# Weight granules of a decoder trunk loaded in pairs: one transfer of 2 MB for two neighbours, ring of ten places

## What was changed

From `w_cq` on, two granules that lie behind one another in the same weight come with one `dma_start`, of 128 partitions by two rows; the second granule of a pair issues nothing. The last six granules still come alone. The wait for a free place and the wait for an earlier landing are now counted from the pair's second granule, while the numbers of `on_the_way` are unchanged. The ring has ten places instead of eleven, and its places are shifted by one so that no pair wraps around its end. Both granules of a pair share one semaphore, so TensorE can begin on neither before all 2 MB have landed.

```diff
--- before.py
+++ after.py
@@ -55,7 +55,8 @@
 LEVELS = 5
 DISTANCES = SEQ + OWN
 DMA = 16
-RING = 11
+RING = 10
+SHIFT = 1
 SPARE = 3
 GRANULE = D
 
@@ -78,6 +79,7 @@
 G_DOWN = (G_GU[1] + 2 * DC, G_GU[2] + 2 * DC, G_GU[2] + 2 * DC + TILES * 4)
 G_END = G_DOWN[2] + TILES * 3
 SPARE_AT = G_AV
+SINGLES = 6
 FILLERS = 3
 FILLED = range(G_END - 24, G_END - 2)
 
@@ -283,6 +285,24 @@
         ring_order = [g for g in range(G_END) if g not in aside]
         ring_at = {g: n for n, g in enumerate(ring_order)}
 
+        neighbours = {}
+        for name, first in (("w_cq", G_CQ), ("w_ck", G_CK), ("w_cv", G_CV), ("w_co", G_CO)):
+            neighbours.update({first + i: d[name][i:i + 2] for i in range(0, DC, 2)})
+        for s in range(3):
+            rows_of = d["w_gu"][s] if s < 2 else d["w_gu_last"]
+            neighbours.update({G_GU[s] + i: rows_of[i:i + 2] for i in range(0, 2 * DC, 2)})
+            at, count = FF_AT[s] // P * TILES, FF_STEPS[s] // P * TILES
+            neighbours.update({G_DOWN[s] + i: d["w_down"][at + i:at + i + 2] for i in range(0, count, 2)
+                               if G_DOWN[s] + i < G_END - SINGLES})
+        landing, turns = {}, [0] * RING
+        for n, g in enumerate(ring_order):
+            if g - 1 in neighbours:
+                landing[g] = landing[g - 1]
+                continue
+            assert g not in neighbours or (n + SHIFT) % RING + 1 < RING
+            turns[(n + SHIFT) % RING] += 1
+            landing[g] = ((n + SHIFT) % RING, DMA * turns[(n + SHIFT) % RING])
+
         @block.sync
         def _(sp):
             for t in range(KT):
@@ -308,19 +328,28 @@
                 if g in aside:
                     continue
                 n = ring_at[g]
-                if n >= RING:
-
-                    sp.wait_ge(granule_used, ring_order[n - RING] + 1)
+                if g - 1 in neighbours:
+                    continue
+                last = n + 1 if g in neighbours else n
+                if last >= RING:
+
+                    sp.wait_ge(granule_used, ring_order[last - RING] + 1)
                 if n >= RING > on_the_way(g):
 
-                    at, turn = (n - on_the_way(g)) % RING, (n - on_the_way(g)) // RING
-                    sp.wait_ge(granule_landed[at], DMA * (turn + 1))
+                    at, count = landing[ring_order[last - on_the_way(g)]]
+                    sp.wait_ge(granule_landed[at], count)
+                if g in neighbours:
+
+                    width = source.shape[-1]
+                    sp.dma_start(ring[:, (n + SHIFT) % RING:(n + SHIFT) % RING + 2, 0:width],
+                                 neighbours[g].rearrange("h p n -> p h n")).then_inc(granule_landed[(n + SHIFT) % RING], DMA)
+                    continue
                 if g < G_END - 1:
-                    sp.dma_start(ring[:, n % RING, 0:source.shape[-1]], source).then_inc(granule_landed[n % RING], DMA)
+                    sp.dma_start(ring[:, (n + SHIFT) % RING, 0:source.shape[-1]], source).then_inc(granule_landed[(n + SHIFT) % RING], DMA)
                     continue
 
                 for part, landed in zip(LAST_PARTS, last_landed):
-                    sp.dma_start(ring[:, n % RING, :].rearrange("p (j n) -> p j n", j=TILES)[:, :, part],
+                    sp.dma_start(ring[:, (n + SHIFT) % RING, :].rearrange("p (j n) -> p j n", j=TILES)[:, :, part],
                                  source.rearrange("p (j n) -> p j n", j=TILES)[:, :, part]).then_inc(landed, DMA)
             sp.wait_ge(res_ready, 3)
             sp.dma_start(out[:, OUT_HALVES[0]], res[:, OUT_HALVES[0]]).then_inc(out_stored, DMA)
@@ -333,8 +362,9 @@
                     pe.wait_ge(spare_landed[g - aside[0]], DMA)
                     return spare[:, g - aside[0], :]
                 n = ring_at[g]
-                pe.wait_ge(granule_landed[n % RING], DMA * (n // RING + 1))
-                return ring[:, n % RING, :]
+                at, count = landing[g]
+                pe.wait_ge(granule_landed[at], count)
+                return ring[:, (n + SHIFT) % RING, :]
 
             def tile(to, j, n=NB, at=0):
                 return to[OWN * j:OWN * (j + 1), at:at + n]
@@ -697,7 +727,7 @@
                         if G_DOWN[s] + k in FILLED:
                             keep_busy()
                         continue
-                    w = ring[:, ring_at[G_END - 1] % RING, :]
+                    w = ring[:, (ring_at[G_END - 1] + SHIFT) % RING, :]
                     for part, landed in zip(LAST_PARTS, last_landed):
                         pe.wait_ge(landed, DMA)
                         for t in range(TILES):
```

## The program it belongs to

```python
h = rmsnorm(x, g[0])
proj = h @ w_in                       # 2048 x 7168, split in 7
attn = dilated_attention(aq, ak, av, rel_bias)
hg = hgrn2(fz, iv, qz, gz, lb, hg_norm)
mix = jnp.concatenate([attn, hg], axis=-1) @ w_out
x = x + rmsnorm(mix, g[1])
hc = rmsnorm(x, g[2])
mn = rmsnorm(mem, g[3])               # 256 memory tokens
cq = hc @ w_cq                        # 4 heads of 512
ck, cv = jnp.split(mn @ w_ckv, 2, axis=-1)
co = softmax(cq @ ck.T * 512 ** -0.5) @ cv @ w_co     # by head
x = x + rmsnorm(co, g[4])
hf = rmsnorm(x, g[5])
gate, up = jnp.split(hf @ w_gate_up, 2, axis=-1)      # 2048 x 11264
x = x + rmsnorm((silu(gate) * up) @ w_down, g[6])     # 5632 x 2048
```

## The kernel as it stood

| what | value |
|---|---|
| time before, median of 3 runs | 861.06 us (860.1 to 861.27) |
| profiled execution, its own time | 858.66 us |
| span of the slowest core in the profile | 856.9 us |
| spans of the eight cores | 853.9 to 856.9 us |
| moved by the core's DMA engines | 286.41 MB, mean 334 GB/s |
| TensorE matmul busy | 623.3 us (73%) |
| VectorE, ScalarE busy | 74.0 us, 66.5 us |
| chain that ended last | DMA 98% |

### One profiled run, no edit

One profiled execution on the slowest core, in us unless ns is written; L12 is line 12 of the kernel. 1 busy time (PEld: TensorE's weight loads), 2 busy tenths in 40 slices (PEclk: granted clock), 3 DMA queues, 4 the chain that ended last, 5 costly groups with the idle time before them and its releaser, 6 DMA issues.

```text
span 856.9 us, 8514 instructions; the slowest of 8 cores (853.9 to 856.9 us)
## 1 busy us (share of the span) xinstructions
PE 623.3 (73%) x3727; PEld 232.2 (27%) x3727; DVE 74.0 (9%) x146; ACT 66.5 (8%) x129; POOL 2.8 (0%) x14
## 2 busy tenths in 40 slices
PE   4998889996778755966556556656666666667997
PEld 1565657892111211711011000100000010002443
DVE  2200264220011100100010000000000000000000
ACT  3200131210030100100010000000000000000000
POOL 1000000000000000000000000000000000000000
PEclk9999999997557678975555555555555555556887
DMA  8999999999999999999999999999999999999997
GB/s 272 341 350 337 332 343 341 344 324 341 338 347 329 344 340 344 327 341 346 346 325 344 336 348 335 346 327 350 343 337 336 346 336 337 338 327 336 343 311 242
DMA packets 42109, 286.41 MB, mean 334 GB/s; under 512 B 4746, under 2 KB 6355, under 8 KB 10452
## 3 DMA queue, kind: packets, MB, share of 16 engines
q1 hardware_dynamic: 41386, 285.41, 98.4%
q10 hardware_dynamic: 688, 0.47, 0.2%
HBM read 285.34 MB, written 0.26 MB: 333 GB/s over the span
## 4 chain that ended last, share of the span: by engine, by line
DMA 98%; SPq 1%; issue 0%; PE 0%; ACT 0%; DVE 0%; DVEq 0%
DMA ring<-in_w_gu 23%; DMA ring<-in_w_down 16%; DMA ring<-in_w_gu_last 10%; DMA ring<-in_w_q 8%; DMA ring<-in_w_cq 6%; DMA ring<-in_w_cv 6%; DMA ring<-in_w_ck 6%; DMA ring<-in_w_co 6%; DMA ring<-in_w_out 4%; DMA ring<-in_w_av 4%; DMA ring<-in_w_gz 3%; DMA ring<-in_w_hv 3%; DMA ring<-in_w_k 3%; SPq L319 1%; PE bank L704 0%
## 5 line engine op out<-in xcount | busy, mean ns | idle before, releaser
L674 PE MATMUL bank<-ring,early 128*32 128x512 f32 (+1 forms) x768 | 166.5, 963 | 98.7 <-DMA ring<-in_w_gu 72.7
L370 PE MATMUL bank<-ring,early 128*32 128x512 f32 x600 | 120.7, 899 | 53.1 <-DMA ring<-in_w_down 25.8
L674 PEld LDWEIGHTS bank<-ring,early 128*32 128x32 f32 x768 | 19.7, 139 | 242.3 <-DMA ring<-in_w_gu 168.1
L471 PE MATMUL bank<-h_t,ring 128*128 128x256 f32 x256 | 59.1, 390 | 6.3 <-DMA ring<-in_w_f 6.3
L471 PEld LDWEIGHTS bank<-h_t,ring 128*128 128x128 f32 x256 | 49.2, 195 | 18.2 <-DMA ring<-in_w_f 8.2
L370 PEld LDWEIGHTS bank<-ring,early 128*32 128x32 f32 x600 | 14.8, 130 | 139.8 <-DMA ring<-in_w_down 59.6
L681 PE MATMUL bank<-ones,consts 128*128 128x256 f32 x132 | 41.0, 456 | 0.0
L399 PE MATMUL bank<-att_t,rows 128*128 128x128 f32 x320 | 37.0, 276 | 1.5 <-DVE att_t L965 0.6
L399 PEld LDWEIGHTS bank<-att_t,rows 128*128 128x128 f32 x320 | 36.3, 192 | 2.3 <-DVE att_t L965 0.8
L377 PE MATMUL bank<-ring,early 128*32 128x512 f32 x128 | 21.0, 739 | 19.1 <-DMA ring<-in_w_ck 18.4
L681 PEld LDWEIGHTS bank<-ones,consts 128*128 128x128 f32 x132 | 27.1, 220 | 26.1 <-issue 22.6
(11 more groups left out here) (148 smaller groups left out, 290.0 us busy)
## 6 DMA issues: line engine op xcount, KB each, us to landing
ring<-in_w_gu SPq DMA_DIRECT2D x64, 1024.0 KB, 12.4
ring<-in_w_down SPq DMA_DIRECT2D x43, 1024.0 KB, 12.1
ring<-in_w_gu_last SPq DMA_DIRECT2D x32, 768.0 KB, 11.7
ring<-in_w_q SPq DMA_DIRECT2D x16, 1024.0 KB, 15.0
ring<-in_w_cq SPq DMA_DIRECT2D x16, 1024.0 KB, 12.5
ring<-in_w_ck SPq DMA_DIRECT2D x16, 1024.0 KB, 12.3
ring<-in_w_cv SPq DMA_DIRECT2D x16, 1024.0 KB, 12.3
ring<-in_w_co SPq DMA_DIRECT2D x16, 1024.0 KB, 12.2
```

The costliest lines, as they stand in the source:

```text
L370: mm = nc.tensor.matmul(tile(to, j), operand, w[:, j * NB:(j + 1) * NB], start=first, stop=last)
L471: mm = nc.tensor.matmul(big[1 + h % 2][:, 0:SEQ], w[:, c * P:(c + 1) * P], h_t[:, c, :], start=c == 0, stop=c == DC - 1)
L674: mm = nc.tensor.matmul(tile(to[half], k, width), op_t[:, i, OWN * j:OWN * (j + 1)], w[:, k * width:(k + 1) * width], start=c == 0, stop=c ...
```

## Forecast, written ahead of the run

The prediction took the kernel to be bound by the weight stream where the change acts. It summed 861.1, plus 3 for two gaps, less 1 to 2 for fewer transfers, to 862.5 us, with a range of 857 to 866.5.

## Timing with the edit

Run time went up by 1.2%.

The changed kernel takes 871.02 us (median of 4 runs, 870.66 to 872.56), beside 860.97 us for the kernel before on the same chip. The ratio is 1.0123, 95% interval 1.0107 to 1.0139: about 10 us slower (10.05 us by the two medians, 10.6 us by the ratio).

A forecast was written before the change was run, and what follows sets the result against it.

The forecast's parts named there:

- The kernel is bound by the weight stream: Where the change acts: DMA engines busy 1.00 of the time at 338 to 341 GB/s; the bytes decide and stay the same.
- The engines run dry twice: Pairs beginning ten and eight granules before the end issue after everything landed; two gaps, 3 to 4 us together.
- Fewer, larger transfers: Paired weight stream: about 110 of some 220 issues and completions go, gaining 0 to 2 us.
- A pair issued with only one pair queued: Before the last ten granules: 2 MB or about 6 us still queued at issue, said to be enough.
- The eleventh place: Weight ring: losing it costs nothing; a ring wait can grow by one or two granules, about 3 us each.
- The other way: Paired stream, 600 us: rate 1% higher, 855 us after gaps; chance of faster by over 0.2% was 0.25.
- TensorE getting two granules at once: TensorE on paired granules: harmless, since it needs 2 of every 3 us.

## Afterwards

### Why the prediction was wrong

**The main cause** of the 1.23% is that the engines run dry twice near the end. The wait for a landing, "three granules back", is counted from a pair's second granule, and so means "the pair directly before"; the pairs that begin ten and eight granules before the end are issued only when nothing is in flight. With this one wait put back to four granules the changed kernel went from a ratio of 1.0123 to 1.0045, some 6.7 us back (give or take 2), and the last 15 MB from 50.5 us to 45.6 us (45.9 before). With only the last three pairs paired and everything else single, the ratio was 1.0085, about 7.3 us. The other 0.45%, about 3.9 us, is mainly a slower weight stream wherever pairs are issued with only one pair still queued.

- *The kernel is bound by the weight stream, and the bytes decide.* Right in kind: the share stays 0.99 to 1.00 up to the tail, and the queue waits for landings.
- *The engines run dry twice, 1.5 to 1.9 us each, together 3 to 4 us, and other cores may take some of it up.* The mechanism was right and the term, 3 us in the sum, was under half of what it measured: 6.7 to 7.3 us. The price was taken from a small store, 1.9 us from issue to landing. A gap is longer. First the engines finish one by one and the last decides (shares of 0.83 and 0.10 in the two windows ahead of the landing); then no packet begins from 824.4 until 827.2, although the next pair was issued at 825.04; then the engines begin one by one (0.55). The missing shares add up to 3.5 and 3.3 us on the slowest core. Little was given back: the mean idleness of the eight cores in the last 15 MB rose from 0.8 to 6.3 us, and these bytes took 4.6 us longer.
- *Fewer, larger transfers gain 0 to 2 us.* Nothing of this appeared. The number of issues saved was also a little high: 99 of 204 go, not 110 of 220. With the tail repaired, 2 MB transfers gave 1.0045 and pairs of 1 MB transfers issued at the same moments gave 1.0043. The Trainium skill, DMA: Bandwidth & Descriptors, section "Rules for kernel authors", asks for at least 1 MiB in a transfer for full bandwidth. This case agrees as far as it goes: single transfers of 1 MB ran at 341 GB/s, and doubling them bought nothing.
- *A pair issued with only one pair queued has 2 MB or 6 us ahead of it, which is enough.* This is the step that failed: the thinner queue was put at nothing. With the two gaps repaired the kernel is still 0.45% slower, some 3.9 us, and with 1 MB transfers issued two at a time in place of the 2 MB transfers it is 0.43% slower, so that most of the loss goes with the moment of issue. A share of 1 to 2 us for the size is not excluded: over the mean of the eight cores' spans the kernel with 1 MB transfers is 2.6 us slower than before, the one with 2 MB transfers 3.9 us. The engines hardly go idle for it (1.2 us more over 190 MB); the same bytes take 4.7 us longer at a share of 0.99 to 1.00. It is worst where the queue became shallowest: in the last third of gate and up the pairs are 1.5 MB, and one of them is all that is queued, in place of four blocks of 0.75 MB. There 25 MB took 2.0 us longer. With three pairs under way one trace has the stream back at 560.2 us (559.7 before, 564.2 with two pairs), and the mean of the eight cores' spans over all executions is 2.4 us above that of before in place of 3.9 us; both point to the depth of the queue. The ratio of the slowest core's time, 1.0034, cannot be told from 1.0045; the last 15 MB of that kernel took 1.5 us longer than before. What makes the packets slower when the queue is thin stays open, and so does the question whether depth alone cures it.
- *The eleventh place costs nothing.* Right: the kernel before with ten places has a ratio of 0.9994 (0.9982 to 1.0007).
- *The other way: a rate 1% higher over 600 us gives 855 us after the gaps are paid.* The sum is off: 861.1 plus 3 less 6 is 858.1 us, and 855 is the figure with the gaps unpaid. The rate went the other way, 341 to 336 GB/s between 500 and 600 us.
- *TensorE getting two granules at once is harmless.* Nothing contradicts it, though no run tested it alone. From TensorE's start on the very last part to the end of the span it is 6.3 us (862.86 to 869.2) as it was 6.5 us (850.38 to 856.9).

The forecast's sum was 3 us for the gaps less 1 to 2 us for the larger transfers. The measured one is about 6.7 us for the gaps plus 3.9 us for the stream: 10.6 us. One term was under half its size, and the stream lost where it had been given a gain.

### What to carry to other kernels

When the unit of a transfer grows, every count that was tuned in old units changes its meaning: look for the place where "so many back" now names the transfer directly ahead, since that empties the queue. Price an emptied queue not by the latency of a small transfer but by the missing busy share around a landing, with the engines' uneven end and start in it; here it was 3.3 to 3.5 us a time on the slowest core. And a DMA share of 1.00 does not mean that the pace cannot fall (341 to 336 GB/s here): compare GB/s. When the unit grows, count also what is still queued at the moment of an issue: here it fell from 3 MB to 2 MB, and three pairs under way brought most of the pace back.

### What was not expected of the hardware

- The pace fell while the engines stayed busy: 341 to 336 GB/s at a share of 1.00 between 500 and 600 us with two 2 MB transfers in turn, and 338 GB/s with 1 MB transfers issued two at a time. Over the eight cores the same window has 341 to 342 GB/s in the kernel before, 334 to 339 in the changed one, and 337 to 340 with three pairs under way.
- TensorE's granted clock rose when granules came in pairs: in 500 to 600 us 0.64 and 52.6 us busy, against 0.51 and 62.1 us in the kernel before. With two 1 MB transfers at the same moments, which TensorE can begin on one at a time, it was 0.53. With pairs TensorE works through two granules on end (for example 3.6 us from 499.2, after a pause of 3.8 us), where it had worked through one (1.9 us from 504.6, after 1.5 us). It was worth nothing here, since TensorE waits for the stream in both kernels.
